# Expert passes of a mixture-of-experts block in three lanes of 64, 32 and 32 rows

### Which function is being tuned?

```python
N_EXPERTS = 64; TOP_K = 6; D_EXPERT = 256; D_MODEL = 1024

def swiglu(x, w1, w3, w2):
    return (jax.nn.silu(x @ w1) * (x @ w3)) @ w2

def moe(xf, router_w, router_b, w1, w3, w2, sw1, sw3, sw2):
    scores = jax.nn.sigmoid((xf @ router_w).astype(jnp.float32))
    _, idx = lax.top_k(scores + router_b.astype(jnp.float32), TOP_K)
    g = jnp.take_along_axis(scores, idx, axis=-1)
    g = g / (jnp.sum(g, axis=-1, keepdims=True) + 1e-20) * ROUTED_SCALE
    return routed_experts(xf, idx, g.astype(xf.dtype), w1, w3, w2) + swiglu(xf, sw1, sw3, sw2)
```

### Which lines change?

Each expert's rows are padded to a multiple of 32, but to no fewer than 64. A pass has three lanes: one of 64 rows, read from the ring, and two of 32 rows, each with its own held weights. Where an expert's rows begin or end at a quarter of a pass, slots within the pass are exchanged so that the expert with two quarters is in the wide lane. The held weights of both narrow lanes have one buffer each, copied in quarters (gate/up) and halves (down), the first ones by VectorE and the others by ACT; TensorE counts each quarter, and does the down product of the pass before in two halves between the quarters. y has three parts, of which two are zeroed ahead, and all three are read and added in the stage that follows. One packed word per pass names the ring places of the three lanes.

The two functions `body` below are those of ACT and VectorE.

```diff
-HALF_Y = TOK
+HALF_UNIT = UNIT // 2
+PARTS_Y = 3
...
-        v.tensor_scalar(cnt, counts, float(UNIT - 1), None, ALU.add)
+        v.tensor_scalar(cnt, counts, float(HALF_UNIT - 1), None, ALU.add)
+        v.tensor_scalar(filled, counts, 0.0, None, ALU.is_gt)
...
-        v.tensor_scalar(cnt, cnt, 6, 6, ALU.logical_shift_right, ALU.logical_shift_left)
+        v.tensor_scalar(cnt, cnt, 5, 5, ALU.logical_shift_right, ALU.logical_shift_left)
...
+        v.scalar_tensor_tensor(pad, filled, float(UNIT), pad, ALU.mult, ALU.max)
...
+    def hold_quarter(self, eng, sources, q):
+        k = slice(2 * q, 2 * q + 2)
+        for lane, at in enumerate(sources):
+            ring = self.m.arena[:, ds(at, 2 * KT * DE)].rearrange("p (h k n) -> p k h n", h=2, k=KT)
+            last = self.copy(eng)(self.held(lane)[:, k], ring[:, k])
+        return last
+
+    def hold_down(self, eng, sources, half):
+        for lane, at in enumerate(sources):
+            ring = self.m.arena[:, ds(at + 2 * KT * DE, 2 * D)].rearrange("p (k n) -> p k n", k=2)
+            last = self.copy(eng)(self.held_down(lane), ring[:, :, half * BANK:(half + 1) * BANK])
+        return last
...
+        def lanes(out, lhs, double, singles, start, stop):
+            te.matmul(out[0:UNIT], lhs[:, 0:UNIT], double, start=start, stop=stop)
+            for lane, w in enumerate(singles):
+                rows = slice(UNIT + lane * HALF_UNIT, UNIT + (lane + 1) * HALF_UNIT)
+                last = te.matmul(out[rows], lhs[:, rows], w, start=start, stop=stop)
+            return last
...
+        def gate_up(b, at, parity, half):
+            for q in (2 * half, 2 * half + 1):
+                if q == 0:
+                    pe.wait_ge(self.held_a, b + 1)
+                else:
+                    pe.wait_ge(self.held_b, 3 * b + q)
+                for k in (2 * q, 2 * q + 1):
+                    last = lanes(out, self.rows_t(parity)[:, k * P:(k + 1) * P], ring[:, k],
+                                 [self.held(i)[:, k] for i in range(2)], k == 0, k == KT - 1)
+                last.then_inc(self.gate_up, 1)
...
+            gate_up(b, at, parity, 0)
             if not first:
-                down(b - 1, self.rank(pe, 0, b - 1))
+                down(b - 1, before, 0)
+            gate_up(b, at, parity, 1)
+            if not first:
+                down(b - 1, before, 1)
...
         def body(b, parity, first):
             if not first:
                 h_out(b - 1)
-                hold_down(b - 1)
-            if first:
-                self.hold(act, 1, 1)
-            act.wait_ge(self.gate_up, b + 1)
+            sources = self.sources(act, b)
+            for q in (2, 3):
+                if not first:
+                    act.wait_ge(self.gate_up, 4 * b - 3 + q)
+                self.hold_quarter(act, sources, q).then_inc(self.held_b, 1)
+            if not first:
+                last_columns(b - 1)
+            following = self.sources(act, b + 1)
+            act.wait_ge(self.gate_up, 4 * b + 4)
             wait_some(act, self.h_made, b)
             a.activation(m.st[:, D:D + 256], m.bank(0)[:, 0:256], ACT.Silu).then_inc(self.silu_done, 1)
-            if not first:
-                self.hold(act, b + 1, 1 - parity)
+            act.wait_ge(self.held_a, b + 2)
+            self.hold_quarter(act, following, 1).then_inc(self.held_b, 1)
...
         def body(b, parity, first):
-            wait_some(dve, self.gate_up, b)
+            if not first:
+                first_columns(b - 1)
+                dve.wait_ge(self.gate_up, 4 * b)
             self.turn_rows(dve, b + 1, 1 - parity)
             wait_some(dve, self.y_free, b)
             self.next_index(b + 3, 1 - parity)
+            self.hold_first(dve, b + 1)
             dve.wait_ge(self.silu_done, b + 1)
...
-                    v.tensor_tensor(self.yin(t), self.yin(t), self.yin2(t), ALU.add)
+                    v.tensor_tensor(self.yin(t), self.yin(t), self.yin(t, 1), ALU.add)
+                    dve.drain()
+                    v.tensor_tensor(self.yin(t), self.yin(t), self.yin(t, 2), ALU.add)
```

More of the change, by code:

```diff
@@ L100, in __init__ @@
         self.h2 = dram("h2", [TOK, D])
-        self.y = [dram(f"y{i}", [2 * HALF_Y, D]) for i in range(2)]
+        self.y = [dram(f"y{i}", [PARTS_Y * TOK, D]) for i in range(2)]
         self.slot_table = dram("slot_table", [TABLE * P, 2], I32)
-        self.block_expert = dram("block_expert", [4, P], I32)
+        self.block_expert = dram("block_expert", [3, P], I32)
         self.stage_done = self.sem("stage_done")
@@ L396, in load_tile @@
             src = m.xres[tok, :]
-            sp.dma_start(self.yin(t), m.y[0][tok, :]).then_inc(self.xl[t % 2], 16)
-            sp.dma_start(self.yin2(t), m.y[0][HALF_Y + t * P:HALF_Y + (t + 1) * P, :]).then_inc(self.xl[t % 2], 16)
+            for part in range(PARTS_Y):
+                sp.dma_start(self.yin(t, part), m.y[0][part * TOK + t * P:part * TOK + (t + 1) * P, :]).then_inc(self.xl[t % 2], 16)
         else:
@@ L419, in hrow @@
     def hrow(self, t):
-        o = (4 + t % 2) * TOK
+        o = LT * QW + D + (t % 2) * D if self.layer else (4 + t % 2) * TOK
         return self.m.mx[:, o:o + D]
@@ L457, in store_x, with yin, junk @@
                      m.st[:, (t % 2) * D:(t % 2 + 1) * D]).then_inc(self.xs[t % 2], 16)
[L459 to L464, removed]
+    def yin(self, t, part=0):
+        if part == 1:
+            o = KT * ODD_IN + (t % 2) * D
+            return self.m.w[:, o:o + D]
+        o = LT * QW + ((3, 4) if part == 0 else (0, 5))[t % 2] * D
         return self.m.mx[:, o:o + D]
+    def junk(self, t):
+        return self.yin(t) if self.layer else self.m.mx[:, LT * QW:LT * QW + D]
     def act(self, act):
@@ L478, in act @@
                 act.drain()
-                a.activation(m.mx[:, LT * QW:LT * QW + D], x, ACT.Square, accum_out=m.ss[:, t:t + 1]).then_inc(self.squared, 1)
+                a.activation(self.junk(t), x, ACT.Square, accum_out=m.ss[:, t:t + 1]).then_inc(self.squared, 1)
                 act.wait_ge(self.varied, t + 1)
@@ L595, in sync @@
         sp.wait_ge(self.zero, 1)
[L596 to L599, removed]
+        for y, tiles in zip(m.y, (NT, LT)):
+            for part in range(1, PARTS_Y):
+                for t in range(tiles):
+                    r = part * TOK + t * P
+                    sp.dma_start(y[r:r + P, :], m.gt[:, 0:D]).then_inc(self.zeroed, 16)
+        sp.wait_ge(self.zeroed, 16 * (PARTS_Y - 1) * (NT + LT))
     def pool(self, pool):
@@ L1553, in sync @@
         sp.wait_ge(self.tabled, 1)
-        for c in range(4):
+        for c in range(3):
             sp.dma_start(m.block_expert[c:c + 1, :].rearrange("o b -> b o"),
-                         self.gt(self.UNITS_I + c, 1).bitcast(I32)).then_inc(self.expert_out, 16)
-        sp.wait_ge(self.expert_out, 64)
-        sp.dma_start(m.regs[0:1, 0:4 * P], m.block_expert.rearrange("c b -> (c b)").unsqueeze(0)).then_inc(self.regs_in, 16)
+                         self.gt(self.LISTS + c, 1).bitcast(I32)).then_inc(self.expert_out, 16)
+        sp.wait_ge(self.expert_out, 48)
+        sp.dma_start(m.regs[0:1, 0:3 * P], m.block_expert.rearrange("c b -> (c b)").unsqueeze(0)).then_inc(self.regs_in, 16)
         sp.wait_ge(self.regs_in, 16)
@@ L1673, in act @@
         act.wait_ge(self.regs_in, 16)
-        self.experts.hold(act, 0, 0)
+        sources = self.experts.sources(act, 0)
+        act.wait_ge(self.experts.held_a, 1)
+        self.experts.hold_quarter(act, sources, 1).then_inc(self.experts.held_b, 1)
         y_out(n - 1)
@@ L1702, in dve @@
         v.tensor_tensor(pstart, pend, pad, ALU.subtract)
+        v.tensor_copy(edge.bitcast(I32), pend)
         dve.drain()
-        v.tensor_tensor(c.place(n),
-                        m.ps[:, 6 * BANK:6 * BANK + n * NE].rearrange("p (t e) -> p t e", e=NE),
-                        along(pstart, 1, [P, n, NE]), ALU.add)
+        v.tensor_copy(first_rows.bitcast(I32), pstart)
+        v.tensor_scalar(edge.bitcast(I32), edge.bitcast(I32), P - 1, None, ALU.bitwise_and)
+        dve.drain()
+        v.tensor_scalar(first_rows.bitcast(I32), first_rows.bitcast(I32), P - 1, None, ALU.bitwise_and)
+        v.tensor_copy(last_row, edge.bitcast(I32))
+        dve.drain()
+        v.tensor_copy(edge, first_rows.bitcast(I32))
+        v.tensor_scalar(last_row, last_row, float(HALF_UNIT), -float(P * TABLE), ALU.not_equal, ALU.mult)
+        dve.drain()
+        v.tensor_scalar(first_rows, edge, float(HALF_UNIT), float(UNIT), ALU.is_equal, ALU.mult)
+        v.tensor_tensor(last_row, pad, last_row, ALU.subtract)
+        dve.drain()
+        v.tensor_scalar(last_row, last_row, -float(HALF_UNIT), None, ALU.add)
+        ranks = m.ps[:, 6 * BANK:6 * BANK + n * NE].rearrange("p (t e) -> p t e", e=NE)
+        over = lambda row: along(row, 1, [P, n, NE])
+        v.tensor_tensor(c.place(n), ranks, over(pstart), ALU.add)
+        v.tensor_tensor(c.early(n), ranks, over(first_rows), ALU.is_lt)
```

(125 more changed lines are left out.)

74 lines of the change are left out of this document (47 added, 27 removed).

### What does the profiler show before the change?

How to read it: one execution, slowest core, us unless ns; L and a number is a source line. 1 busy time by engine, 2 the same in 40 slices (tenths; PEclk the granted TensorE clock), 3 DMA queues, 4 the chain that set the end, 5 groups by cost and what they waited for, 6 DMA issues and landing times. The chain is left out here.

```text
span 3088.5 us, 44515 instructions
## 1 busy us (share of the span) xinstructions
PE 2835.8 (92%) x12375; PEld 1229.9 (40%) x12376; DVE 1119.7 (36%) x1821; ACT 1186.7 (38%) x1333; POOL 976.3 (32%) x951
## 2 busy tenths in 40 slices
PE   5999989988999999999948998889899999999995
PEld 2445544443333333333315544445443333333332
DVE  2212215532333333333316633745613333333332
ACT  1211002213555555555522102742225555555550
POOL 1100010045555555455520000100065555545550
PEclk7999999989999999999978999999899999999997
DMA  8430356417988898999676102013168899999995
GB/s 333 178 143 1 121 211 238 178 51 288 344 296 295 290 324 282 376 370 327 174 250 232 39 1 58 1 62 143 49 239 310 292 365 353 373 379 363 362 317 183
DMA packets 152619, 709.59 MB, mean 230 GB/s; under 512 B 38402, under 2 KB 39710, under 8 KB 95836
## 3 DMA queue, kind: packets, MB, share of 16 engines
q1 hardware_dynamic: 91348, 539.96, 44.4%
q0 software_dynamic: 58160, 157.64, 19.4%
q10 hardware_dynamic: 3032, 11.02, 0.9%
HBM read 622.55 MB, written 121.51 MB: 241 GB/s over the span
## 5 line engine op out<-in xcount | busy, mean ns | idle before, releaser
L1977 PE MATMUL ps<-arena,bc 128*64 x2224 | 982.1, 594 | 16.1 <-DVE bc L2071 10.1
L1978 PE MATMUL ps<-ht,bc 128*64 128x512 f32 x2224 | 982.2, 594 | 0.0
L1936 POOL DMA_INDIRECT bc<-h,kv x580 | 585.6, 1010 | 208.9 <-issue 178.4
L2037 ACT COPY ht<-arena 128x2048 f32 x282 | 521.8, 1897 | 156.4 <-issue 95.9
L1977 PE MATMUL ps<-arena,st 128*64 x1112 | 510.0, 602 | 25.3 <-issue 17.3
L1977 PEld LDWEIGHTS ps<-arena,bc 128*64 128x64 f32 x2224 | 294.6, 137 | 573.1 <-issue 570.6
L1978 PE MATMUL ps<-ht,st 128*64 128x512 f32 x1112 | 510.0, 602 | 0.0
L2071 DVE STREAM_TRANSPOSE bc<-bc 128x1024 f32<-128x1024 f32 x141 | 290.6, 2061 | 20.7 <-DMA bc<-h,kv 20.7
L1978 PEld LDWEIGHTS ps<-ht,bc 128*64 128x64 f32 x2224 | 294.6, 137 | 0.0
L1977 PEld LDWEIGHTS ps<-arena,st 128*64 128x64 f32 x1112 | 153.9, 139 | 345.7 <-issue 345.7
L2051 ACT COPY ht<-arena 128x2048 f32 x139 | 264.3, 1901 | 48.8 <-DMA arena<-exp_w_down 43.6
(11 more groups left out here) (259 smaller groups left out, 2993.0 us busy)
## 6 DMA issues: line engine op xcount, KB each, us to landing
arena<-exp_w_gate SPq DMA_DIRECT2D x128, 1024.0 KB, 9.9
arena<-exp_w_up SPq DMA_DIRECT2D x128, 1024.0 KB, 15.9
arena<-exp_w_down SPq DMA_DIRECT2D x128, 1024.0 KB, 17.3
arena<-ada_w POOLq DMA_DIRECT2D x40, 1024.0 KB, 7.9
xres<-st SPq DMA_DIRECT2D x28, 512.0 KB, 4.0
arena<-y SPq DMA_DIRECT2D x28, 512.0 KB, 5.6
y<-gt SPq DMA_DIRECT2D x20, 512.0 KB, 5.9
bc<-h,kv POOLq DMA_INDIRECT x580
```

The source lines that it names most:

```text
L1936: g.indirect_dma_start(out=self.rows(parity)[:, c * 256:(c + 1) * 256], out_offset=None, in_=h2, in_offset=bass.IndirectOffsetOnAxis(ap=m. ...
L1977: te.matmul(out[0:UNIT], lhs[:, 0:UNIT], first, start=start, stop=stop)
L1978: return te.matmul(out[UNIT:P], lhs[:, UNIT:P], second, start=start, stop=stop)
L2037: a.copy(held[:, k], ring[:, k]).then_inc(self.held_gu, 1)
```

### How long did it take before?

| | |
|---|---|
| median of 3 runs | 3097.85 us |
| span of the profiled execution | 3088.5 us |
| PE (TensorE) busy | 2835.8 us, 92% |
| ACT busy | 1186.7 us, 38% |
| DVE (VectorE) busy | 1119.7 us, 36% |
| POOL (GpSimd) busy | 976.3 us, 32% |
| DMA moved | 709.59 MB, mean 230 GB/s |

### Did it help?

New time over old: 1.5255, so slower.

The changed kernel takes 4724.0 us (median of 4 runs, 4722.74 to 4724.85) against 3098.67 us (median of 4 runs on the same chip): a ratio of 1.5255, 95% interval 1.5233 to 1.5278. It is slower by half; the prediction said 3,054 us, 2,990 to 3,110.

What follows compares the result with a forecast made beforehand. The prediction took TensorE to limit the expert stages, except layer 1, held by DMA. It summed 3,098 - 65 (layer 0) - 15 (layer 1) + 36 (additions) = 3,054 us, range 2,990 to 3,110.

Steps and rivals of the forecast that it cites:

- three lanes to cost a pass no more than two: Expert stages: four 32-column products of the side modulation run at once, so a three-lane pass stays at about 10.9 us.
- The number of passes: Expert stages: padding to multiples of 32 leaves about 124 of 139 passes, worth 163 us if TensorE stayed the limit.
- Layer 1 at the DMA limit: Expert stage of layer 1: DMA at 1.01 of its share and 361 GB/s, so a gain of only 15 us.
- padding moves nothing: Expert stages: padding rows move no bytes; the software queue carried 0.77 MB a pass, where 128 full rows would be 1.05 MB.
- let layer 0 rise from 323 to 361 GB/s: Expert stage of layer 0: DMA rate can rise towards 361 GB/s, giving about 65 of its 75 us.
- The copies into single buffers: Expert stages: doubled held copies, split over ACT and VectorE, some 8.5 of 10.9 us each; they fit, under 1 us slack.
- the other side, at 3,140 us: Expert stages: single-buffered copies stall each of 124 passes 1.2 us more than counted, some 3,140 us; slower given 0.14.
- the forecast "faster": Whole kernel: faster than before, chance 0.77; within 0.3% 0.09, slower 0.14.
- The additions around the stages: Added work for y and the lists: 36 us in the sum, from about 18, 13 and 5 us.
- the third part of y where layer 1 reads it: A third y tile for each of ten, 5.2 MB or 15 us at 361 GB/s, with an add each: about +18 us.
- for it at the end: End of the kernel: 4 MB more to read, where TensorE waits for y: about +13 us.
- the list arithmetic: Added arithmetic on the lists: about +5 us.

### Why was the prediction wrong?

**The main cause: matmuls of 64 and of 32 columns don't run at the same time.** The prediction took three lanes to cost a pass no more than two, because four 32-column products of the side modulation ran at once (40.0 us for 320). That row is true and doesn't carry the step: those four all had one width, and so did the two 64-column lanes of the kernel before. No row showed two widths together. A pass has 12 steps, each the product of 128 input rows for all lanes. In the changed kernel each step became two turns, 1.00 us of the wide lane and then 0.98 us of the two narrow ones, instead of 0.86 us for everything, and 12 steps a pass over 128 passes make the loss: the kernel took 4,724.0 us instead of 3,098.7 us. With nothing changed in the kernel before but its second lane cut into two matmuls of 32 columns it took 4,932.8 us instead of 3,099.0 us; with the second lane merely narrowed to 32 columns, less work and still two streams, 4,893.2 us. With everything of the change kept but both lanes 64 columns wide it took 3,154.6 us, and with four lanes of 32 columns 3,161.8 us. So 1,569 of the 1,625 us are the unequal widths. The steps alone would give 128 x 12 x 1.12 us = 1,720 us; less shows because with equal lanes TensorE idles 134 us in the expert stages, and in the changed kernel, whose long turns cover most such waits, 27 us.

The Trainium skill, "TensorEngine Tiling (Array Packing)", section "Key Properties", says that changing the tiling mode, not merely the tile, drains TensorE. The traces agree as far as they show it: matmuls of one width start 0.43 us apart, 0.16 us before the modelled end of the one ahead, while after a change of width the next starts only 0.07 us before the modelled end of the other's turn (3811.60 us, against 3810.62 + 1.05 us). The price of one exchange was measured by ordering the same matmuls in groups of two steps, 12 fewer exchanges a pass: 4,521.8 us instead of 4,724.0 us, 0.13 us each. Most of the loss isn't this price but the overlap that is gone. A step has two turns of 0.86 us of streaming where it had one, 0.86 us more, and two exchanges of 0.13 us.

**The number of passes: right in kind, too large.** Padding to multiples of 32 was to leave about 124 passes, 15 fewer. It left 128, 11 fewer, 5 of them in layer 0 and 6 in layer 1. The average of 15.5 rows of padding per expert didn't hold: 128 x 128 slots for 13,824 rows are 20 per expert. The rows per expert that the reference's router gives for its own inputs say why. By them multiples of 64 need 75 and 64 passes, as the kernel before had. Multiples of 32 alone would need 68 and 57; but 9 experts of layer 0 and 5 of layer 1 have 32 rows or fewer and get 64, which with the filled last passes makes 70 and 58. At 10.9 us the four passes are 44 us of the expected gain.

**Layer 1 at the DMA limit, padding moves nothing: borne out, and true of layer 0 too.** The software queue moved 157.61 MB after and 157.64 MB before, with 11 passes fewer. The prediction then let layer 0 rise from 323 to 361 GB/s and gave it 65 us. With equal lanes, where the pass count can show itself, it didn't rise: 309 GB/s over the whole stage against 310 before, and the stage took 5 us longer instead of 65 us less. TensorE idle grew from 24 to 62 us there and from 18 to 72 us in layer 1. The window read for the prediction (0.92 and 323 GB/s) is an average of stretches at the limit and stretches below it. Two 40 us pieces of it, in the kernel before (behind the window's length stands TensorE's busy time, at the end PEclk, DMA share and GB/s):

```profile
1300.00:1340.00 40.00, 40.00 (x206) 14.66 (x204) 13.53 (x15) 21.88 (x19) 21.05 (x19) 1.00 1.03 381
1460.00:1500.00 40.00, 39.87 (x212) 14.81 (x210) 12.08 (x14) 21.51 (x18) 21.02 (x19) 1.00 0.69 205
```

And with equal lanes, where TensorE waits in the piece at the limit:

```profile
1140.00:1180.00 40.00, 38.72 (x196) 13.55 (x194) 19.98 (x27) 28.55 (x34) 21.00 (x18) 0.99 0.64 192
1260.00:1300.00 40.00, 31.49 (x150) 10.65 (x148) 17.42 (x23) 22.85 (x26) 15.76 (x13) 0.91 1.02 392
```

The ring of five experts doesn't even those out, so the unused share was not to be had. When each refill brought half the bytes, the kernel with equal lanes fell from 3,154.6 to 3,072.0 us and TensorE's idle time to 5 of 200 us. An estimate from these runs puts the 59 us that layer 0 missed (5 fewer passes are 54 us, and it took 5 us more) in three parts: 33 us came back with half the bytes, 21 us are 0.3 us more in each of 70 passes (next paragraph), and the first pass begins 5 us later after the first expert load. Whether TensorE waited for the weights themselves or for gathers slowed beside them wasn't separated. Layer 1 took 27 us more where the prediction had 15 us less, and 46 us came back there with half the bytes, in spite of one pass more. The likely reason is that VectorE now waits for weights of the next pass before it makes the product that the current pass needs; that order was not tested alone.

**The copies into single buffers: not the main cause.** They were the way in which the prediction could have ended on the other side, at 3,140 us. Both engines nearly fit beside TensorE. With equal lanes and half the weight bytes, a pass took 11.2 us instead of 10.9 us, about 39 us in all, which the prediction had at nothing: TensorE's down product begins 0.3 us after VectorE's copy of the held down weights ends, and every second pass takes 11.6 us instead of 10.9 us. With equal lanes the kernel is in fact slower than before by 56 us (ratio 1.0182), so the forecast "faster" fails even with the width cost taken out.

**The additions around the stages: the sum near, by luck.** 36 us were counted: 18 us for the third part of y where layer 1 reads it, 13 us for it at the end, 5 us for the list arithmetic. In the changed kernel the part of the span between the expert stages, which holds the first of these reads, grew by 3 us; the DMA share was 0.52 where these reads are, so they probably lie beside other work. The end grew by 15 us. The time before the passes begin grew by 13 us in layer 0 (first product at 763.3 us instead of 750.0 us) and by 11 us in layer 1 (131.8 us instead of 120.5 us after the last store of the stage before), 25 us instead of 5. That is 43 us in all; two terms that were far off cancel each other in part.

### What carries over to other kernels?

Evidence that tiles run side by side on TensorE holds for the widths it was seen with: before lanes are cut unequally, look for a row in which both widths overlap, or put the cut alone into the old kernel and time it. Where lanes of two sizes are wanted, cut the wide one into lanes of the small width: four lanes of 32 columns took 3,161.8 us where two of 64 took 3,154.6 us. And before fewer passes are given a gain, ask in each stage whether the bytes fall with them; a stage whose DMA share is an average of 0.9 may already wait for its bytes in every stretch that matters.

### What did the runs show of the hardware that was not expected?

- Two matmul streams of 64 and 32 columns take turns: 1.00 and 0.98 us, against 0.86 us for two of 64 or four of 32 columns side by side.
- An exchange of widths costs 0.13 us by itself, on top of the lost overlap (4,724.0 us against 4,521.8 us in one run with 12 fewer exchanges a pass).
- Four 32-column float32 streams start within 0.02 us of each other and take the time of two 64-column ones, with no loss (936 us busy for gate and up, against 934 us), though they come as twice as many instructions.
- VectorE copied 128x1024 float32 from SBUF to SBUF in 0.70 us, ACT in 1.04 us (means in the changed kernel).
